# Mixture-of-experts rounds: the transpose of a round's rows moved behind the previous eviction, and the down weights issued from ScalarE's queue

### Which function is being tuned?

```
D_MODEL = 1024; N_GROUPS = 4; EXPERTS_PER_GROUP = 8; TOP_K = 2; D_EXPERT = D_MODEL // 4

def hier_moe(x, w_rg, b_rg, w_re, b_re, wg, wu, wd):
    ...
    comb = (one_hot(g_idx, N_GROUPS)[:, :, None] * (pg_sel[:, None] * w_e)[:, None, :])
    y = jnp.zeros_like(x)
    for g in range(N_GROUPS):
        hg = jnp.einsum('td,edf->tef', x, wg[g])
        hu = jnp.einsum('td,edf->tef', x, wu[g])
        hh = jax.nn.silu(hg) * hu * comb[:, g, :, None]
        y = y + jnp.einsum('tef,efd->td', hh, wd[g])
    return y
```

### Which lines change?

In VectorE's loop the transpose of round n+2 ahead of the eviction of y(n) is replaced by the transpose of round n+3 behind it; the one of round 2 goes ahead of the loop. GpSimd asks for the rows of round n+4 instead of n+3 ahead of the scatter of round n, with the rows of round 3 asked for ahead of the loop. The loads of the down weights during the rounds are taken from SyncE, and ScalarE issues them, after the Tanh of round n+1 and ahead of its eviction of y(n). The first seven of them stay with SyncE.

```diff
@@ SyncE
-            gone = 0
             for r in range(NU):
                 for e in range(NE):
                     if e + NG < NE and last_round(e) == r:
                         sp.wait_ge(gu_ps, r + 1)
                         load_gu(e + NG)
-                for e in range(NE):
-                    if e + ND < NE and last_round(e) == r - 1:
-                        sp.wait_ge(y_ps, 2 * r)
-                        load_dn(e + ND)
-                        gone = e + ND
-            assert gone == NE - 1
@@ GpSimd
             pool.wait_ge(lists_in, 16)
+            gather(3)
             for n in range(NU):
-                if n + 3 < NU:
-                    gather(n + 3)
-                if n + 3 == NU:
+                if n + 4 < NU:
+                    gather(n + 4)
+                if n + 4 == NU:
                     pool.wait_ge(vtab_ok, 1)
...
@@ ScalarE
+            def load_dn(e):
+                act.dma_start(wdn[e % ND], a["wexp"][e, :, GUW:]).then_inc(dn_in[e % ND], 16)
+
             for n in range(NU):
                 unit_th(unit(n + 1))
+                for e in range(NE - ND):
+                    if last_round(e) == n - 1:
+                        act.wait_ge(y_ps, 2 * n)
+                        load_dn(e + ND)
                 if n + 2 == NU:
                     unit_x(unit(NU))
                 unit_y(unit(n))
@@ VectorE
             unit_h(unit(0))
+            turn(2)
             for n in range(NU):
                 unit_h(unit(n + 1))
-                if n + 2 < NU:
-                    turn(n + 2)
-                elif n + 2 == NU:
+                if n + 2 == NU:
                     unit_x(unit(NU))
                 unit_y(unit(n))
+                if n + 3 < NU:
+                    turn(n + 3)
```

### What did one profiled run look like?

How to read it: one execution, slowest core, us unless ns; L and a number is a source line. 1 busy time by engine, 2 the same in 40 slices (tenths; PEclk the granted TensorE clock), 3 DMA queues, 4 the chain that set the end, 5 groups by cost and what they waited for, 6 DMA issues and landing times.

```text
span 851.5 us, 11673 instructions
## 1 busy us (share of the span) xinstructions
PE 750.2 (88%) x4323; PEld 377.2 (44%) x4323; DVE 392.6 (46%) x1078; ACT 226.0 (27%) x550; POOL 218.7 (26%) x258
## 2 busy tenths in 40 slices
PE   6999999689999989999999327999999899989956
PEld 4666665356666655455555202333333333333322
DVE  0556565564367464576665712233322332133168
ACT  2766765400523525221111100011110111001113
POOL 1011100100121121132232362444444344432111
PEclk9999999788999999999999658999999999999978
DMA  9301200120101011873324744999999999986277
GB/s 325 127 26 40 92 32 1 63 94 0 56 0 56 0 50 54 326 285 137 119 77 169 326 162 156 364 411 412 398 416 411 414 408 402 417 345 246 102 313 284
DMA packets 32169, 172.80 MB, mean 203 GB/s; under 512 B 8915, under 2 KB 10123, under 8 KB 21850
## 3 DMA queue, kind: packets, MB, share of 16 engines
q1 hardware_dynamic: 21858, 153.28, 45.9%
q0 software_dynamic: 9632, 17.39, 5.6%
q10 hardware_dynamic: 624, 1.38, 0.5%
HBM read 154.90 MB, written 27.50 MB: 214 GB/s over the span
## 4 chain that ended last, share of the span: by engine, by line
PE 69%; DVE 13%; issue 5%; another core or an unknown queue 5%; ACT 4%; DMA 3%; POOL 0%; DVEq 0%; SPq 0%; ACTq 0%; POOLq 0%
PE PS L1880 20%; PE PS L1596 7%; PE PS L1733 6%; PE PS L1741 6%; DVE RD L1495 4%; PE PS L1717 4%; PE PS L1708 3%; PE PS L1597 3%; PE PS L1896 2%; PE PS L1625 2%; PE PS L1779 2%; PE PS L1697 2%; PE PS L1581 2%; DMA BIG<-ypair 2%
## 5 line engine op out<-in xcount | busy, mean ns | idle before, releaser
L1880 PE MATMUL PS<-BIG,RD 128*32 128x512 f32 x1536 | 174.5, 607 | 41.6 <-DVE RD L1495 41.6
L1880 PEld LDWEIGHTS PS<-BIG,RD 128*32 128x32 f32 x1536 | 56.1, 112 | 143.6 <-issue 143.6
L1473 DVE SCALAR_TENSOR_TENSOR RD<-RD,PS 128x256 f32<-128x256 f32 x25 | 10.5, 421 | 206.1 <-ACT RD L983 206.1
L752 POOL DMA_INDIRECT RD<-xtab,rot x96 | 96.6, 1007 | 30.9 <-issue 30.0
L1896 PE MATMUL PS<-BIG,RD 128*32 128x512 f32 x672 | 87.2, 592 | 0.0
L983 ACT ACTIVATE RD<-PS 128x256 f32<-128x256 f32 x25 | 9.6, 384 | 247.2 <-PE PS L1880 185.6
L1596 PE MATMUL PS<-BIG 128*128 128x512 f32 x128 | 66.6, 602 | 4.5 <-DMA BIG<-in_wqkv 2.9
L776 POOL DMA_INDIRECT ypair<-RD,pids x25 | 25.9, 1035 | 155.7 <-DVE RD L1489 150.1
L1717 PE MATMUL PS<-BIG 128*128 128x344 f32 x192 | 58.6, 467 | 0.0
L1733 PE MATMUL PS<-BIG 128*128 128x512 f32 x128 | 58.2, 598 | 0.0
L1741 PE MATMUL PS<-BIG 128*128 128x512 f32 x128 | 57.7, 595 | 0.0
(11 more groups left out here) (292 smaller groups left out, 1062.5 us busy)
## 6 DMA issues: line engine op xcount, KB each, us to landing
BIG<-in_wexp SPq DMA_DIRECT2D x33, 2048.0 KB
BIG<-in_wexp SPq DMA_DIRECT2D x29, 1024.0 KB
BIG<-ypair SPq DMA_DIRECT2D x8, 1024.0 KB, 9.8
xin<-in_x SPq DMA_DIRECT2D x13, 512.0 KB
BIG<-in_wxy SPq DMA_DIRECT2D x4, 1024.0 KB, 4.8
xin<-in_wexp SPq DMA_DIRECT2D x4, 1024.0 KB
BIG<-x2d SPq DMA_DIRECT2D x1, 4096.0 KB
out_y<-RD SPq DMA_DIRECT2D x8, 512.0 KB, 4.6
```

The lines of the kernel that those rows point to most:

```text
L752: pool.indirect_dma_start(xg[:, p3, j * CHUNK_D:(j + 1) * CHUNK_D], None, xtab.rearrange("t (q e) -> (t q) e", q=NQ), bass.IndirectOffsetO ...
L1880: o = MM(PS[own, 2 + p2, :], xgT[:, p2, at:at + STRIP], wgu[expert(n, j) % NG][:, k * 512:(k + 1) * 512], start=(k == 0), stop=(k == KD - 1))
```

### What were the times without the change?

| what | value |
|---|---|
| median of 3 runs | 856.1 us (853.23 to 856.56) |
| the profiled execution's own time | 853.47 us |
| its span | 851.5 us |
| TensorE (matmul) busy | 750.2 us, 88% |
| VectorE busy | 392.6 us, 46% |
| ScalarE busy | 226.0 us, 27% |
| GpSimd busy | 218.7 us, 26% |
| q1, the queue of SyncE's transfers | 153.28 MB, 45.9% of 16 DMA engines' span |
| mean TensorE clock granted | 0.944 of full speed |

### What was predicted before the run?

TensorE was taken to bound the rounds, with gaps, and DMA to be the limit on the gain. Removing 20.1 us of transpose waits, less 2 us for gaps filled by later waits, gave 856.1 - 18 = 838 us, range 833 to 851.

### What happened to the run time?

The edit cost 1.1% of the run time.

| what | before | after |
|---|---|---|
| median of 10 runs | 855.24 us (853.19 to 857.55) | 864.27 us (861.29 to 868.43) |
| ratio | | 1.0112, 95% interval 1.0087 to 1.0137 |
| the profiled execution's own time | 853.47 us | 858.50 us |
| its span | 851.5 us | 856.5 us |
| mean TensorE clock granted | 0.944 | 0.932 |

The change makes the kernel 1.1% slower. The profiled execution of after is the quickest of all its executions, so the losses at the median are probably larger than those read from its trace.

What follows compares the result with a forecast made beforehand.

Steps and rivals of the forecast that it cites:

- The transposes hold TensorE up 20.1 us in 19 waits, and the new order removes them: In the rounds, TensorE waits about 1.06 us each for transposes of the next rows; turning rows earlier saves 20.1 us at best.
- the 18 us forecast: Whole kernel: 20.1 us saved at best, less 2 us for gaps that a later wait fills; 856.1 - 18 = 838 us.
- The faster rounds ask for 9% more than the DMA engines give, and the six gate and up buffers absorb the lag: DMA in the rounds: some 446 GB/s asked against 410; weights lag 17 us, absorbed almost wholly by over 40 us of buffering.
- A third busy queue makes the gathered rows and scattered results late: DMA queues in the rounds: TensorE would wait for DMA instead, giving 857 us; within 0.5% had chance 0.09, slower 0.05.
- If rows are late, the rounds keep their old length, 857 us: Rounds, if gathered rows and scattered results are late: TensorE waits for DMA instead of transposes, and the time is 857 us.
- The 21.5 us at the start of the rounds stay: Start of the first round: TensorE's longest wait for a transpose, 21.5 us, is not shortened by the change.
- ScalarE issues the loads inside idle time: ScalarE in the rounds: each down load costs it a third of a microsecond to issue, inside idle time.

### Why was the prediction wrong?

The main cause of the slower time is that the down weights, in a queue of their own, take turns away from GpSimd's queue, so that gathered rows and scattered results come late. With the down loads put back on SyncE and the rest of the change kept, the kernel took 841.81 us against 858.36 us (ratio 0.981, 0.977 to 0.985). With only the down loads moved it took 864.50 us (ratio 1.008, 1.006 to 1.011). The whole change is at 864.27 us against 855.24 us (ratio 1.011, 1.009 to 1.014).

1. *The transposes hold TensorE up 20.1 us in 19 waits, and the new order removes them.* Right. Those waits are gone in after, and the undisturbed rounds take 10.8 us instead of 11.9. With the new order of transposes and row requests alone, and no load moved, the kernel took 16.5 us less than the one before it, near the 18 us forecast. That it came so near is partly luck: the start of its rounds came 6.3 us later (point 5), for which the forecast had no term, so its waits account for 13.8 us only.

2. *The faster rounds ask for 9% more than the DMA engines give, and the six gate and up buffers absorb the lag.* Right with the new order alone, where the rounds did run faster: TensorE waited at most 1.1 us for weights while the engines gave 415 GB/s from 560 to 600 us. The whole change put it to the test less, since its late rows slowed the rounds. How much reserve is left isn't measured. With the whole change but all weight loads of the rounds in ScalarE's queue, VectorE waited for no rows, yet TensorE waited 11.1 us in the last rounds, most likely for weights, and the gain was gone: 855.04 against 855.05 us.

3. *A third busy queue makes the gathered rows and scattered results late.* This was named as the strongest way to the other side, with 0.14 for all that isn't faster, but the sum had nothing for it, and this is the step that failed. The numbers to weigh it could be had from the trace before: GpSimd's queue has 5,556 packets through in the 200 us from 540 to 740 us, some 28 per us, and rounds of 10.8 us ask for about 31 by an estimate from this (with the new order alone the trace has 5,942, or 30 per us). From 588 to 604 us it had 466 packets through beside one weight queue's 465 with the new order alone, 29 per us, and 546 in before, 34 per us. With the whole change, in the same stretch and beside two weight queues, it had 288, 18 per us, and the weight queues 288 and 272. The load of the engines was 1.01 in this stretch in before and after alike, so neither their share nor GB/s shows this; the packets of each queue do, and only in the stretch ahead of late rows: over 200 us the queue had 5,556 and 5,407. The Trainium skill has a rule that fits this in "DMA: Bandwidth & Descriptors", section "Queues, rings and completion order": each engine goes round robin between the queues that have work, one whole packet at a time. The traces agree, if a packet recorded by the profile is taken for such a packet, in the stretch of 588 to 604 us (288, 272, 288 with two weight queues; 465, 466 with one). With the down loads cut into pieces of 2048 bytes it was 280, 754 and 517, which the rule doesn't give with each recorded packet as one turn. So that a second weight queue makes the rows late is shown, and that it does so by turns is read from the equal counts.

   Late scatters then held GpSimd up for 49.7 us, and with it the next requests for rows. That the second weight queue is at fault, and not ScalarE's issuing or the later time of the loads, was shown by putting all weight loads of the rounds in ScalarE's queue: VectorE then waited for no rows in the rounds.

4. *If rows are late, the rounds keep their old length, 857 us.* The price was too low. With the old order of the transposes, moving the down loads cost 0.8%; on top of the new order it cost 3.1% (ratio 1.011 against 0.981). The new order decides what a late row holds up, and its faster rounds also need the row sooner; how much each adds was not told apart. The transpose stands ahead of the next hidden values in VectorE's order. It waited up to 9.9 us for its rows, with the hidden values behind it, and TensorE then idled for 13.2 us in four waits (23.8 us in five, less 10.6 us at the start). After three of the idle times 64 matmuls took 8.24, 9.43 and 9.65 us instead of 7.07, as the granted clock had fallen from 2.4 to 1.2 GHz for a stretch (0.50 of full speed from 625 to 630 and from 708 to 712 us): 6.1 us more. That is 19.3 us given back for 20.1 us won.

5. *The 21.5 us at the start of the rounds stay.* They did (21.4 us), but the sum had no term for GpSimd's earlier requests. A fifth set of rows is now asked for while the first matmuls run, and ScalarE's first Tanh comes 5.6 us later (524.03 against 518.39 us). With that set held back until the first matmuls had signalled, the Tanh was at 518.59 us. With the new order alone it was late too, at 524.67 us.

Points 1, 4 and 5 add up: 20.1 us less, 13.2, 6.1 and 5.6 us more, which is 4.8 us more; the spans differ by 5.0 us. Terms under 1 us each are left out, such as the second set of 64 matmuls, which took 9.60 us instead of 8.95 at the lower clock. The median has moved by 9.0 us. The profiled execution is the quickest, and which rounds are disturbed most likely differs from run to run; that was not looked at.

6. *ScalarE issues the loads inside idle time.* Right in the change as made, wrong when each load was cut in four. ScalarE was then held in its own issues for 92.3 us in ten waits, and the kernel took 867.40 us.

### What carries over to other kernels?

When the DMA engines are full, ask before moving a stream of large transfers to a second issuing engine what it does to a queue of small packets. Here that move made the small packets late. Compare the packets per microsecond that the small-packet queue needs with what it gets, in the stretch ahead of an instruction that waits and not on average. In this kernel the large streams did best in SyncE's one queue, in the order of their use (841.81 us). An instruction that waits for a DMA should not stand ahead of work that the bottleneck needs, and a change with two halves should be priced and run half by half: here one is worth 1.9% and the other costs 0.8%, and yet together they cost 1.1%.

### What did the runs show of the hardware that was not expected?

- ScalarE's first Tanh of the rounds follows the end of GpSimd's burst of indirect requests, not the recorded matmuls. The 64 matmuls that it waits for are recorded from 504.8 to about 515 us in before, in after and with the fifth set held back; the burst ends at 516.30, 521.54 and 516.40 us, and the Tanh starts at 518.39, 524.03 and 518.59 us. SyncE's transfer that waits for the same signal starts within 0.1 us of each. Ends of matmuls are modelled in the profile, and the granted clock was at its lower level, so whether the matmuls or their signal are late stays open. That holding back the burst moves it was shown.
- A hint of the same is in the loaded rounds of before: in one round the burst ends at 576.58 us and the Tanh starts at 577.42 us, 0.8 us later and about 1.5 us after the recorded end of its matmuls, against 0.1 us at 788.5 us, where there is no burst. This wasn't tested.
- An engine can be held by its own transfers: with 84 requests of 256 KB between 540 and 740 us instead of 21 of 1024 KB, ScalarE was stuck before its next instruction for up to 18.6 us. The profile names no releaser for this wait; that a full queue is the cause is inferred.
